# Mamba-2 mixer of a four-layer trunk: spread product over 128 rows, and gate tiles moved among the head slots

**Profile.** The page is one execution under the profiler, slowest core; times in us unless marked ns, Lnnn a source line. Parts: engine busy times, 40 slices in busy tenths (PEclk is TensorE's granted clock), DMA queues, the critical chain, the costliest instruction groups (busy, mean ns, idle before and its releaser), DMA issues.

```text
span 1726.7 us, 26947 instructions
## 1 busy us (share of the span) xinstructions
PE 1689.3 (98%) x9539; PEld 1044.3 (60%) x9708; DVE 1149.3 (67%) x1965; ACT 1098.4 (64%) x1566; POOL 1232.4 (71%) x1776
## 2 busy tenths in 40 slices
PE   7999999999999999999999999999999999999999
PEld 4556666666566556666665666666656665566665
DVE  6986777228888865777328858775248886677720
ACT  7887666446877756666445876665455665866632
POOL 7867777877556648777877657778766554777785
PEclk9999999999999999999999999999999999999999
DMA  7334444545233225444544124444433332444453
GB/s 274 113 98 134 147 147 143 157 148 181 74 98 101 96 86 169 149 149 148 151 150 133 38 74 141 148 147 151 153 122 99 99 99 75 134 150 148 148 156 120
DMA packets 65614, 226.53 MB, mean 131 GB/s; under 512 B 8149, under 2 KB 9045, under 8 KB 65109
## 3 DMA queue, kind: packets, MB, share of 16 engines
q1 hardware_dynamic: 64236, 221.89, 40.7%
q10 hardware_dynamic: 1245, 2.92, 0.6%
HBM read 222.48 MB, written 2.10 MB: 130 GB/s over the span
## 4 chain that ended last, share of the span: by engine, by line
PE 77%; DVE 8%; ACT 8%; issue 4%; POOL 3%; DMA 0%; SPq 0%; DVEq 0%; ACTq 0%; POOLq 0%
PE psum L310 24%; PE psum L320 23%; PE psum L352 12%; PE psum L356 11%; POOL w_rest L281 3%; ACT w_big L251 2%; DVE psum L1658 1%; PE psum L2333 1%; ACT psum L1502 1%; PE psum L2369 1%; ACT L1537 1%; PE psum L2350 1%; DVE arena L1703 1%; ACT L1518 0%; ACT psum L1537 0%
## 5 line engine op out<-in xcount | busy, mean ns | idle before, releaser
L281 POOL TENSOR_TENSOR w_rest<-w_panel,w_big 128x256 bf16<-128x256 f32 x1660 | 1169.7, 742 | 417.2 <-ACT w_big L251 416.7
L310 PE MATMUL psum<-x_big,w_big 128*128 128x512 f32 x2248 | 622.4, 416 | 7.5 <-ACT x_big L402 6.4
L320 PE MATMUL psum<-x_rest,w_rest 128*128 128x512 bf16 x2132 | 519.1, 381 | 9.2 <-DVE x_rest L505 1.9
L251 ACT ACTIVATE w_big<-w_panel 128x1024 fp32r<-128x1024 f32 (+1 forms) x414 | 417.0, 1032 | 170.4 <-PE psum L356 84.6
L310 PEld LDWEIGHTS psum<-x_big,w_big 128*128 128x128 f32 x2248 | 418.8, 189 | 123.8 <-issue 13.8
L320 PEld LDWEIGHTS psum<-x_rest,w_rest 128*128 128x128 bf16 x2248 | 198.9, 98 | 270.2 <-issue 65.5
L738 DVE SCALAR_TENSOR_TENSOR psum<-ffn_raw,params,psum 128x512 f32<-128x512 f32 x352 | 264.5, 751 | 7.2 <-ACT psum L692 1.0
L730 DVE TENSOR_TENSOR ffn_raw<-psum,rstd 128x512 f32<-128x512 f32 x176 | 121.3, 691 | 128.9 <-PE psum L320 119.8
L692 ACT ACTIVATE psum<-ffn_raw,params 128x512 f32<-128x512 f32 x176 | 137.4, 782 | 101.2 <-DVE ffn_raw L730 100.9
L352 PE MATMUL psum<-g_big,w_big 128*128 128x512 f32 x704 | 199.6, 423 | 0.0
L572 DVE SCALAR_TENSOR_TENSOR x_resid<-psum,x_resid 128x512 f32<-128x512 f32 x64 | 43.8, 689 | 224.3 <-PE psum L356 201.5
(11 more groups left out here) (281 smaller groups left out, 1655.4 us busy)
## 6 DMA issues: line engine op xcount, KB each, us to landing
w_panel<-in_up SPq DMA_DIRECT2D x176, 512.0 KB, 3.5
w_panel<-in_dn SPq DMA_DIRECT2D x64, 448.0 KB, 3.2
w_panel<-in_ssd_in SPq DMA_DIRECT2D x41, 512.0 KB, 3.5
w_panel<-in_dn SPq DMA_DIRECT2D x32, 512.0 KB, 3.5
w_panel<-in_hgrn_in SPq DMA_DIRECT2D x32, 512.0 KB, 3.5
w_panel<-in_lru_in SPq DMA_DIRECT2D x18, 512.0 KB, 3.5
w_panel<-in_ssd_out SPq DMA_DIRECT2D x16, 512.0 KB, 3.5
w_panel<-in_swa_in SPq DMA_DIRECT2D x12, 512.0 KB, 3.4
```

The source lines that it names most:

```text
L251: act.activation(k.w1[:, slot, 0:words], k.w[:, slot, 0:words], ACT.Copy, scale=(SHIFT - 1) / SHIFT).then_inc(k.s("panel_big"), 1)
L281: rest = pool.tensor_tensor(k.w2[:, slot, a], k.w[:, slot, a], k.w1[:, slot, a].bitcast(F32), ALU.subtract)
L310: pe.matmul(out, k.w1[:, slot, q * m:(q + 1) * m], k.x1[:, q, :], start=q == 0, stop=False)
L320: mm = pe.matmul(out, k.w2[:, slot, q * m:(q + 1) * m], k.x2[:, q, :], start=False, stop=q == DT - 1)
```

**Timings so far.**

| what | value |
|---|---|
| median of 3 runs | 1728.33 us (1727.93 to 1728.77) |
| profiled execution, its own time | 1728.53 us |
| its span | 1726.7 us |
| TensorE busy (matmul) | 1689.3 us, 98% |
| VectorE, ScalarE, GpSimd busy | 1149.3, 1098.4, 1232.4 us |
| from 380 to 660 us (second mixer and its surroundings): TensorE, VectorE, ScalarE, GpSimd busy | 273.89, 219.76, 202.68, 172.51 us of 280 |
| TensorE's waits in that stretch: for ScalarE's exp of the spread product / for VectorE's states | 1.4 / 1.2 us |
| ScalarE table loads in that stretch ahead of SiLUs / ahead of the heads' exp | 17 / 9, 1.28 us each |
| granted TensorE clock | 1.00 throughout |

**Reference program.**

```python
def _ssd_mixer(h, w_in, conv_w, conv_b, dt_bias, a_log, d_skip, norm_w, w_out):
    proj = h @ w_in                      # z (gate), then x, B, C (conv), then dt
    xbc = jax.nn.silu(_causal_dwconv(xbc, conv_w, conv_b))
    dt = jax.nn.softplus(dt_raw + dt_bias)
    x_dt = x_c * dt_c[..., None]
    cs = jnp.cumsum(dt_c * a, axis=2)
    decay = jnp.exp(jnp.where(causal, seg, -jnp.inf))      # seg = cs[l] - cs[s]
    cb = jnp.einsum('bclgn,bcsgn->bclsg', c_c, b_c)
    y_diag = jnp.einsum('bclsgr,bcsgrp->bclgrp', cb[..., None] * decay, x_dt)
    states = jnp.einsum('bclgn,bclgr,bclgrp->bcgrpn', b_c, decay_to_end, x_dt)
    ...
    y_off = jnp.einsum('bclgn,bcgrpn,bclgr->bclgrp', c_c, prev, jnp.exp(cs))
    y = (y_diag + y_off) + xs * d_skip
    y = y * jax.nn.silu(z)
    y = _rmsnorm(y over each group) * norm_w
    return y @ w_out
```

**Patch.** The spread product reads 128 rows instead of 24: rows 24 to 127 of its stationary operand are zeros that GpSimd writes once, and the copy of the 24 rows from memory is issued later, after the zeros. In groups 1 to 3 the gate tiles of kinds 6 and 7 move to positions 2 and 4 of ten, and x tiles 3, 4, 5 to positions 5, 6, 7. The SiLUs of positions 1 and 3 of these groups run one slot later, together with those of positions 2 and 4.

```diff
--- before.py
+++ after.py
@@ -1150,7 +1150,7 @@
         self.odd_right = self.table[:, P + P // 2:SSD_TABLE].bitcast(BF16).rearrange("p (c n) -> p c n", c=NC)
         self.left_words = a.take(SSD_LEFT)
         self.left = self.left_words.bitcast(BF16)
-        self.right, self.pairs = k.y2[:, 0:SSD_T:SSD_TG, :], k.y2[0:SSD_ROWS, 1:SSD_T:SSD_TG, :]
+        self.right, self.pairs = k.y2[:, 0:SSD_T:SSD_TG, :], k.y2[:, 1:SSD_T:SSD_TG, :]
 
         self.m, self.cb = a.take(2, S), a.take(S)
         self.ecs, self.off, self.b_t = a.take(384), a.take(384), a.take(384)
@@ -1184,12 +1184,17 @@
 SSD_EARLY_ORDER += [(o, q) for o in range(SSD_EARLY) for q in range(SSD_T // 2, SSD_EARLY_K)]
 
 
-SSD_KINDS = [[6, 7, 0, 1, 2, 3, 4, 5, 8, 9]] + [[0, 1, 2, 3, 4, 6, 5, 7, 8, 9]] * (SSD_G - 1)
+SSD_KINDS = [[6, 7, 0, 1, 2, 3, 4, 5, 8, 9]] + [[0, 1, 6, 2, 7, 3, 4, 5, 8, 9]] * (SSD_G - 1)
 SSD_LAST = 10 * SSD_G
 SSD_TURN = [10, 20, 30, 40]
 SSD_FILL = [(0, 1, 1), (0, 1, 0), (0, 0, 1), (0, 0, 1), (0, 0, 1), (0, 0, 1), (1, 0, 2)]
 SSD_DT_STEPS = (1, 2)
 SSD_LATE = range(2, 8)
+
+
+def ssd_silu_slot(n):
+
+    return n + 2 if n in SSD_LATE or n > 10 and n % 10 in (1, 3) else n + 1
 
 
 def ssd_events():
@@ -1262,10 +1267,7 @@
             ev.append(("normed", norm_at[n - 1], 0))
         if conv:
             ev.append(("round", n - 1, 0))
-        if n - 2 in SSD_LATE:
-            ev.append(("silu", n - 2, 0))
-        if conv and n - 1 not in SSD_LATE:
-            ev.append(("silu", n - 1, 0))
+        ev += [("silu", i, 0) for i in (n - 2, n - 1) if 0 <= i < SSD_LAST and ssd_silu_slot(i) == n]
         if n in SSD_DT_STEPS:
             ev.append(("dt", 0, n))
         if n - 1 in norm_at:
@@ -1383,7 +1385,7 @@
                 pe.wait_ge(k.s("ssd_y_split"), SSD_TG * g)
         if h:
             pe.wait_ge(k.s("ssd_off"), h // 2)
-        pe.matmul(k.ps[:, 7, 0:384], b.pick_pair(g, r), b.right[0:SSD_ROWS, g, P:],
+        pe.matmul(k.ps[:, 7, 0:384], b.pick_pair(g, r), b.right[:, g, P:],
                   start=True, stop=True).then_inc(k.s("ssd_cs_spread"), 1)
 
     def out(g, t):
@@ -1471,10 +1473,13 @@
     act.dma_start(b.table, k.dram["ssd_table"][:, 0:SSD_TABLE]).then_inc(k.s("ssd_table_landed"), 16)
     for rows in (slice(0, SSD_ROWS), slice(SSD_BLOCK0, P)):
         act.dma_start(b.left_words[rows], k.dram["ssd_tables"][rows, 0:SSD_LEFT]).then_inc(k.s("mixer_landed"), 16)
-    for rows, lo, to in ((slice(SSD_ROWS, P), 0, b.right), (slice(0, SSD_ROWS), S // 2, b.pairs)):
+
+    def by_group(to, rows, lo):
         words = k.dram["ssd_tables"][rows, SSD_LEFT + lo:SSD_LEFT + lo + S // 2]
         act.dma_start(to[rows].bitcast(F32), words.unsqueeze(1).to_broadcast([words.shape[0], SSD_G, S // 2])
                       ).then_inc(k.s("mixer_landed"), 16)
+
+    by_group(b.right, slice(SSD_ROWS, P), 0)
 
     def dt(g, i):
         if i:
@@ -1487,6 +1492,8 @@
     def decays(g, part):
         if part != 1:
             return
+        act.wait_ge(k.s("ssd_pairs_zeroed"), 1)
+        by_group(b.pairs, slice(0, SSD_ROWS), S // 2)
         act.wait_ge(k.s("ssd_end_diff"), 1)
         ends = k.ps[:, 6, 0:P].rearrange("p (c h) -> p c h", h=SSD_DT)
         act.activation(b.dec, ends, ACT.Exp).then_inc(k.s("ssd_decays"), 1)
@@ -1568,8 +1575,14 @@
             do[what](g, i)
 
 
+SSD_ZEROED = 5
+
+
 def ssd_gpsimd(pool, k, panel):
 
+    if panel == SSD_ZEROED:
+        pool.wait_ge(k.s("panel_used"), k.panel0["ssd_in"])
+        pool.memset(SsdBuffers(k).pairs.bitcast(F32), 0.0).then_inc(k.s("ssd_pairs_zeroed"), 1)
     g, t = divmod(panel - 4 - SSD_TURN[0] - 3, 10)
     if not (0 <= g < SSD_G - 1 and t < SSD_TG):
         return
```

**Estimate beforehand.** TensorE was taken to bound the stage, busy in 274 of 280 us. The sum was 1728.3 + 9.5 (chain) - 0.6 (last group's gain), about 1737 us, expected between 1726 and 1742; slower 0.68, faster 0.16, within 0.2% 0.16.

**Outcome.** The kernel now needs 0.68% more time.

The kernel with the change takes 1740.76 us (median of 4 runs, 1738.70 to 1741.29), against 1728.15 us before: ratio 1.0068, 95% interval 1.0056 to 1.0080. It is 12.6 us slower.

What follows compares the result with a forecast made beforehand.

Steps and rivals of the forecast that it cites:

- The chain from the late bias to the late norm products: Slot after the norm: ScalarE's bias ready near 528 or 527.4, VectorE's taps (2.34 us) first, norm products near 529.7, not 524.85.
- The last link, from the norm products to TensorE: y_rest products, evictions and next group's chunk scaling follow late on VectorE, which had 0.57 us to spare; TensorE's x turn waits.
- The size of the chain: About 4 us a group, some perhaps hidden, in three groups: 9 to 12 us, 9.5 in the sum; these groups' gains swallowed.
- The gains: Spread matmuls and table loads taken from ScalarE: together at most 4 us, as TensorE waited for ScalarE only 1.4 us.
- The two pairs of table loads: Two pairs at 1.28 us go from ScalarE in each of three groups; relief of an engine other than TensorE pays little.
- The spread product: Matmul of 24 rows takes 0.33 us, the next starts 0.27 after; estimated saving 0.15 us for each of 16, 2.4 us.
- the last group's part: Only the last group keeps its gain, 0.6 us; the other groups' gains lie ahead of the wait and are swallowed.
- The memset and the later copy: The memset costs about 1 to 2 us of GpSimd once; it and the later copy are off the path.

**Why the prediction was right in direction and short in size.**

The forecast was 1737 us, slower by about 9; the kernel took 1740.8, slower by 12.6. The main cause of the slowdown is the conv tile that moved to position 7: it is evicted in the slot behind the norm's root, and its late bias and its taps hold up the norm products and then TensorE. With the tile order alone, and the spread product left as it was, the kernel took 1740.95 us; with the full change, but a gate tile back in position 7, it took 1727.73 us (ratio to before 0.9993, interval 0.9984 to 1.0003). With both gates kept among the heads, and only VectorE's norm products put ahead of the late tile's taps, it took 1732.59 us.

**The chain from the late bias to the late norm products: right.** The prediction said that ScalarE's bias of this tile would queue behind the exp table load, the root, a rounding, the Silu table load and a SiLU, and that VectorE's taps and so the norm products would start late. The trace after shows this: VectorE stands 3.22 us for the bias, and the products start at 534.1 us.

**The last link, from the norm products to TensorE: another one than predicted.** The prediction had the turn of x (the transposes of the next group) wait for VectorE's own later work: the split into y_rest, evictions and the scaling of the chunks. TensorE does wait at the turn, 2.98, 2.99 and 3.92 us, but for ScalarE: the SiLU of the late tile, which stands behind ScalarE's copies of the norm products. In the second group that SiLU ends at 538.9 us and the turn starts at 539.0, while the y_rest split ends only at 539.2. The scaling of the chunks costs TensorE 0.69 us more within the turn, seen where the clock stayed at 1.00. With the norm products put ahead of the late taps the waits for that SiLU were 1.80, 1.82 and 2.73 us.

**The size of the chain: 9.5 us for three groups, with the gains of the heads swallowed by it. It was 7.4 us.** In the kernel with the full change and 12 spare matmuls on TensorE in each of the first two waits, which took 1737.58 us, the clock stayed at 1.00. There the groups from scores to scores were 57.59, 57.60 and 56.34 us long, against 55.37, 55.37 and 53.41 before: 2.2, 2.2 and 2.9 us, net of the head gains. Two terms were off. The norm products began 46.5 us behind the scores, where the prediction had 47.4, because the heads saved 1.50 us a group and not 0.6. And the four products took 2.74 us instead of 3.69. So the head gains were not swallowed: a chain that starts from the heads' end moves with them.

**TensorE's clock: not in the prediction.** After each of the three waits TensorE ran for a stretch at a granted clock of one half (1.2 instead of 2.4 GHz). In the first group the clock fell during the wait, 0.8 us before its end; in the other two it fell 1.1 and 0.6 us after TensorE had begun to work again. The means from the norm sum to the next scores are 0.85, 0.92 and 0.91 in the three groups. Against the kernel with the spare matmuls, which ran at 1.00 in all three, the groups of the full change are 1.99, 0.86 and 1.19 us longer, 4.0 us in all. In medians, filling two of the three waits gave back 3.2 us (1737.58 against 1740.76 us). The Trainium skill, "TensorE: Matmul & The Clock Gate", section "What's actually happening", says that the array is throttled by default and that activity releases it. The traces agree in that every stretch at half clock in the mixer follows a wait; one wait of 3.84 us was followed by none.

The sum came near the measured time partly by luck. The chain was put 2.1 us too high, while the clock, 4.0 us, and 1.16 us by which the kernel was late already at the first scores were not in it.

**The gains: at most 4 us, bounded by TensorE's small waits for ScalarE. They were 4.8 us, and for another reason.** The heads took 37.51 instead of 39.01 us a group, 4.5 us in three groups, and the last group gained 0.3. The prediction began with TensorE as the engine that bounds the stage, where relief of another engine pays little. In the head slots this was wrong: they came every 6.87 us, as long as ScalarE needed, and with the tile order alone, TensorE's work unchanged, they took 37.86 us a group, 1.14 less. The two pairs of table loads that the prediction counted are not what gave this. With the full change but every SiLU in the slot behind its tile, the table loads are all back, and the heads took 37.23 us; that kernel took 1737.82 us, 2.9 less than the full change. What is left is that the gate tiles need no bias and no taps in these slots; that this alone gives the 1.14 us was not tested.

**The spread product: 2.4 us on TensorE forecast, 3.0 measured, but worth nothing by itself.** With 128 rows the next matmul starts 0.17 us after it instead of 0.27, and it starts 1.03 instead of 1.12 us after the four matmuls ahead: 0.19 us for each of 16. The gaps of about 0.1 us on each side of the 24-row matmul are gone with 128 rows. The Trainium skill, "TensorEngine Tiling (Array Packing)", section "Key Properties", says that a change of the tiling mode drains TensorE. The gaps would fit this, if a matmul of 24 rows among those of 128 is such a change, which no row shows. Alone the wider product left the kernel at 1729.35 us (ratio 1.0004, interval 0.9994 to 1.0013): the head slots still came every 6.87 us, and TensorE's waits for ScalarE's exp doubled to 2.8 us. On top of the new tile order it shortened the heads by 0.36 us a group. The prediction kept only the last group's part, 0.6 us; it was 0.3.

**The memset and the later copy, off the path: right as far as could be seen.** The memset took 0.95 us. TensorE waits 0.9 to 1.6 us near 414 us in every profile except the one of before, behind a weight panel that landed late for ScalarE; it is there without memset and later copy too, so it is not theirs. What causes it stays open.

**What to carry to other kernels.**

Before moving a tile from a cheap slot to a dear one, write down each engine's queue for the slot that receives it: here three taps cost little, but the bias that they need stood behind a table load and a root on another engine, and all of VectorE's queue stood behind the taps. Relief counts only where the engine that sets the pace gets it, and a small sum of waits does not say how much that is. TensorE was 97% busy in the head slots and waited little there, and yet they became 1.14 us a group shorter when gate tiles took the place of conv tiles in them. The cheaper spread product was worth nothing alone, and 0.36 us a group with the new tile order. When a change makes TensorE wait for some 3 us, reckon with more than the wait, as the work behind it may run at half clock.

**What the runs showed of the hardware that was not expected.**

The clock after a wait did not follow from the length of the wait alone. Waits of 1.80 and 1.82 us left it at 1.00, waits of 2.98, 2.99 and 3.92 us were followed by half clock, and so was one of 2.73 us, in the kernel with the norm products first:

```profile
588.00:604.00 16.00, 13.58 (x60) 7.57 (x61) 10.36 (x17) 7.16 (x11) 6.55 (x10) 0.89 0.30 99
```

But the wait of 3.84 us was not, in the kernel with spare matmuls in the first two waits (1.00 from 580.50 to 599.30 us). What the half clock cost differed too, after waits of the same length in one kernel: 1.99 us in the first group of the full change and 0.86 in the second, where the clock fell only when TensorE was at work again. Other runs of the kernel with spare matmuls, at a mean clock of 0.998, took up to 2.3 us more than the profiled one (1738.57 against 1736.23 us), so a part of the spread between runs of one kernel may be this.

Four products of VectorE from two operands in SBUF into PSUM took 3.69 us before, and with the norm products first, but 2.74 us in the full change. This goes with GpSimd. Before, GpSimd's four panel products run beside them, and are slow themselves; in the full change these were done at 532.1, before VectorE began at 534.11. GpSimd's products in the second group, first before, then after:

```profile
525.66 4.17 POOL L281 TENSOR_TENSOR w_rest<-w_panel,w_big 128x256 bf16<-128x256 f32 x4 [1.69 <-ACT w_big L251]
```

```profile
529.32 2.81 POOL L281 TENSOR_TENSOR w_rest<-w_panel,w_big 128x256 bf16<-128x256 f32 x4 [2.69 <-ACT w_big L251]
```

Taken one by one, a product of VectorE lasts 1.23 us beside GpSimd's and 0.75 us otherwise, whether ScalarE rounds or copies meanwhile or not; one of GpSimd lasts about 1.2 instead of 0.7 us. So the products that the change made late were also cheaper, by 0.95 us a group. No run changed GpSimd's work alone.
